# SyncE's order over the experts of a mixture-of-experts layer: gate and up loads ahead of the down load

## The chip, the cores and the metric

The kernel runs on one core of a Trainium2 chip. The metric is the device time of one launch in microseconds: the median of three runs. One more execution was profiled; the rows of the trace and the stretches of time named in the text are of that one, counted from the start of its span.

## What is computed

One layer of a hybrid backbone over 1024 latent tokens and 256 context tokens of width 1024 in float32: a normalized, modulated input goes through four token mixers (latent attention, a long convolution, Fourier mixing, neighbourhood attention), their outputs are gated, merged and projected, and then comes the part that the change touches, a mixture of 16 experts (hidden width 256) of which each token uses two. The reference computes every expert for every token and weighs most of them with zero:

```
def hier_moe(h, w_group, b_group, w_expert, b_expert, w_gate, w_up, w_down):
    ...
    for gi in range(MOE_GROUPS):
        sl = slice(gi * MOE_PER_GROUP, (gi + 1) * MOE_PER_GROUP)
        a = jnp.einsum('td,edf->tef', h, w_gate[sl])
        u = jnp.einsum('td,edf->tef', h, w_up[sl])
        act = jax.nn.silu(a) * u * weights[:, gi, :, None]
        out = out + jnp.einsum('tef,efd->td', act, w_down[sl])
    return out
```

A last RMSNorm closes the kernel.

## The kernel before, in words

Every engine has its own program, and semaphores counted order them. For the mixture, the kernel sorts the 2048 (token, expert) pairs by expert into tiles of 128 rows, each tile of one expert. `expert_of` holds the expert of each tile, `pair_count` the number of tiles divided by two; with these inputs it is 12, so 24 tiles. Two tiles at a time go through two sets of buffers (m = 0 and 1): `slot_x` (the gathered rows), `slot_hT` (transposed), `expert_slots` (gate and up weights, 1 MB each), `w_down` (1 MB), `slot_y`. So a buffer of tile j is used again by tile j+2.

What each engine does for them:

- **SyncE** (SP, lines 471 to 497) loads weights. `load_gate_up` reads the tile's expert number from SBUF and issues two loads, of gate and of up (L474), both counted in `in_expert[m]`; `load_down` issues one (L479), counted in `in_down[m]`. In the loop, SP waits on `pe_au` (gate_up of tile j is done) and loads gate and up of tile j+2, then waits on `pe_down` (both halves of down of tile j are done) and loads down of tile j+2. SP is one program in order: what stands behind a wait is not issued.
- **GpSimd** (POOL, L582 to L586) gathers the 128 rows of tile j+2 by an indirect DMA of 512 KB once TensorE has transposed those of tile j.
- **TensorE** (PE): `gate_up(j)` is 8 products of 128x128 by 128x512 in float32, in the trace 16 matmuls of line L1468 that read `ring` and `branches`, after the waits on `in_expert`, `act_h` and `dve_h`; `rows(j)` is 8 transposes (L1941); `down(j)` is 4 products, 8 matmuls of L1468 that read `arena`, after the wait on `in_down`; `hidden(j)` is 2 transposes (L1961). All matmuls are issued by one helper and have its line. The order is written out:

```
            with pe.Fori(0, pairs - 1) as i:
                for m in range(2):
                    gate_up(i * 2 + (m + 1), 1 - m, i + m)
                    pe.wait_ge(in_slots[m], i * 16 + 32)
                    rows(m)
                    down(i * 2 + m, m, i)
                    hidden(i * 2 + (m + 1), 1 - m)
```

  so with j for the tile of gate_up, a turn is gate_up(j), rows(j+1), down(j-1), hidden(j).
- **ScalarE** (ACT) modulates half of the transposed rows (L823), takes the SiLU (L829) and stores the tile's result of 512 KB to DRAM (L833). **VectorE** (DVE) modulates the other half (L1406), multiplies (L1413), copies the transposed hidden values (L1419) and weighs the two halves of down (L1427).

The semaphores `pe_au`, `pe_x`, `pe_actT` and `pe_down` start at `FREE` (6), so that waits of the first tiles pass. `pe_au` rises by one a tile, `pe_down` by two.

After the loop, rows are gathered back by token (POOL, L605), added to the residual (DVE, L1450 and L1451), normalized (L1459 to L1462) and stored.

Of the kernel before, what the change touches and what calls it, by code (L numbers as in the profile page):

```python
# [38 lines left out]
EXPERTS, HID = 16, 256  # L39
# [4 lines left out]
FREE = 6  # L44
# [34 lines left out]
def hybrid_flow_backbone(nc, out, x, c, ctx, c_ctx, ada_w, ada_b, norm1_g, norm2_g, w_in, mla_q_norm, mla_w_uq,  # L79
# [6 lines left out]
    with stack:  # L86
# [182 lines left out]
        expert_of = ints[:, 34:68]  # L269
# [105 lines left out]
        def _(sp):  # L375
# [92 lines left out]
                sp.wait_ge(s["dve_x1n"], i + 1)  # L468
                sp.dma_start(rows_dram[i * P:i * P + P, :], x1n[:, i, :]).then_inc(rows_stored, 16)

            def load_gate_up(j, m):
                e = sp.value_load(expert_of[0:1, bass.ds(j, 1)], min_val=0, max_val=EXPERTS - 1)  # L472
                for n, w in enumerate((moe_w_gate, moe_w_up)):
                    sp.dma_start(expert_slots[:, m, :, n * HID:n * HID + HID],  # L474
                                 w[0, bass.ds(e, 1)].rearrange("e (t p) f -> p (e t) f", p=P)).then_inc(in_expert[m], 16)
                return e

            def load_down(e, m):
                sp.dma_start(w_down[:, m, :, :], moe_w_down[0, bass.ds(e, 1)].rearrange("e (t p) d -> p (e t) d", p=P))\  # L479
                  .then_inc(in_down[m], 16)  # L480

            sp.wait_ge(s["dve_table"], 1)
            sp.wait_ge(s["pe_out"], 3 * TT)
            sp.wait_ge(rows_stored, 16 * (TT + 2))
            for m in range(2):
                sp.sem_inc(y_stored[m], 16)
                load_down(load_gate_up(m, m), m)
            pairs = sp.value_load(pair_count, min_val=8, max_val=16)  # L490

            with sp.Fori(0, pairs - 1) as i:
                for m in range(2):
                    sp.wait_ge(s["pe_au"], i * 2 + m + 1 + FREE)
                    e = load_gate_up(i * 2 + m + 2, m)
                    sp.wait_ge(s["pe_down"], i * 4 + 2 * m + 2 + FREE)
                    load_down(e, m)

            for i in range(TT):
                sp.wait_ge(s["dve_fin"], i + 1)  # L500
# [965 lines left out]
        def _(pe):  # L1466
# [285 lines left out]
            for g in range(10):  # L1752
                if g >= 4:
                    pe.wait_ge(s["act_nqk"], g - 3)
                    pe.wait_ge(s["dve_nqk"], g - 3)
                _, lo, n = na_group(g)
                col = (g % 2) * P + (0 if g < 4 else BW)
                for k in range(KT):
                    last = mm(bank(g % 4, 0, n), w[:, k, col:col + P], hT[:, k, lo:lo + n], k == 0, k == KT - 1)
                last.then_inc(s["pe_nqk"], 1)  # L1760
# [147 lines left out]
            for m in range(3 * TT):  # L1908
                t, (_, w) = m % TT, OUT_PASSES[m // TT]
                if t == 0:  # L1910
                    pe.wait_ge(s["in_w_out"], 16 if m == 0 else 32)
                if m >= 8:
                    pe.wait_ge(s["dve_x1"], m - 7 if m < 20 else m - 3)
                for k in range(KT):
                    last = mm(out_bank(m, w.shape[-1]), merged[:, k, t * P:t * P + P], w[:, k, :], k == 0, k == KT - 1)
                last.then_inc(s["pe_out"], 1)
                if m == 2 * TT:
                    pe.wait_ge(s["in_router"], 64)
                if m >= 2 * TT:
                    follow(t)  # L1920
# [167 lines left out]
```

## Time and profile before

| what | value |
|---|---|
| runs, median of 3 (lowest to highest) | 2067.07 us (2065.03 to 2071.69) |
| the profiled execution's own time | 2059.41 us |
| its span in the profile | 2057.6 us |
| mean granted TensorE clock | 0.944 of 2.4 GHz |
| PE busy, share of the span | 1825.9 us, 89% |
| DVE, ACT, POOL busy | 40%, 18%, 8% |
| HBM read and written | 205.54 and 29.36 MB |
| gate, up, down loads | 24 each, 1024 KB each |
| median from issue to landing: gate, up, down | 9.9, 12.3, 8.4 us |

The 1.8 us between the profiled execution's own time and its span lie around the span. The busy share of PE is an average over many stages; the expert loop is one of them, from about 1647 us (its first loads) to 2008 us (its last matmul). A load is asynchronous: SP is held only while it issues it. The time to landing counts from the issue and includes the time that the load waits behind others in the queue.

### The profile page before, as it was taken

The page shows a single profiled execution, that of the slowest core. Times are in us where ns is not written, and L with a number is a line of the kernel's source. Part 1 is how long each engine was busy: PE and PEld are TensorE (multiplying, and loading weights), DVE is VectorE, ACT ScalarE, POOL GpSimd, SP SyncE. Part 2 cuts the span into 40 slices and gives each one's busy share as a digit, 9 for nine tenths or more (in the row PEclk, how much of TensorE's full clock was granted, in tenths as well). Part 3 has the DMA queues.
Part 4 walks back from the last instruction along what each step waited for, and adds up shares of the span by engine and source line. Part 5 has one row for each costly group of instructions (what it writes and reads, how often), then busy time and mean ns, then how long its engine had stood idle before and what let it go on. Part 6 is the DMA issues. An engine that isn't in the chain of part 4 may idle for free. (4 is left out here: it accounts for less than half of the span.)

```text
span 2057.6 us, 20376 instructions
## 1 busy us (share of the span) xinstructions
PE 1825.9 (89%) x7107; PEld 1173.8 (57%) x7107; DVE 831.7 (40%) x1533; ACT 371.7 (18%) x747; POOL 156.0 (8%) x235
## 2 busy tenths in 40 slices
PE   5789999998899999999999999999999668888880
PEld 1344456445566665978777777777785434434440
DVE  5771343434444432167644434344223422222226
ACT  0422100102322320035300101010004211111112
POOL 3500000000000010034200000000000010000003
PEclk9999999999999999889999999999999788999895
DMA  4350232462000000210121111121261087888776
GB/s 159 148 204 0 82 138 89 151 220 102 1 1 0 0 1 17 65 42 0 44 52 41 51 41 51 31 51 41 74 235 60 22 293 262 302 294 294 261 241 255
DMA packets 142629, 227.22 MB, mean 110 GB/s; under 512 B 10167, under 2 KB 105872, under 8 KB 140401
## 3 DMA queue, kind: packets, MB, share of 16 engines
q1 hardware_dynamic: 133361, 192.96, 28.4%
q0 software_dynamic: 5760, 20.97, 2.9%
q10 hardware_dynamic: 3456, 12.58, 1.5%
q8 instruction: 33, 0.54, 0.1%
q14 instruction: 19, 0.16, 0.0%
HBM read 205.54 MB, written 29.36 MB: 114 GB/s over the span
## 5 line engine op out<-in xcount | busy, mean ns | idle before, releaser
L1468 PE MATMUL psum<-arena 128*128 (+8 forms) x1752 | 318.5, 339 | 32.1 <-DVE arena L1384 8.5
L1468 PEld LDWEIGHTS psum<-arena 128*128 128x128 f32 (+2 forms) x1752 | 243.2, 189 | 103.4 <-issue 67.2
L1468 PE MATMUL psum<-ring,branches 128*128 128x512 f32 x512 | 250.3, 648 | 46.8 <-DMA ring<-in_moe_w_up_dram 43.7
L1468 PE MATMUL psum<-normed_parts,ring_parts 128*128 128x512 f32 x512 | 226.0, 441 | 0.1
L1468 PEld LDWEIGHTS psum<-ring,branches 128*128 128x128 f32 x512 | 104.6, 209 | 175.8 <-issue 173.3
L1468 PE MATMUL psum<-normed_parts,arena_parts 128*128 128x512 f32 x512 | 200.3, 391 | 0.0
L1468 PE MATMUL psum<-ring_parts 128*128 128x512 f32 x512 | 199.5, 390 | 0.0
L1468 PE MATMUL psum<-normed,ring 128*128 128x512 f32 (+1 forms) x416 | 174.2, 581 | 5.4 <-ACT branches L744 2.2
L1468 PEld LDWEIGHTS psum<-normed,ring 128*128 128x128 f32 x416 | 79.4, 191 | 99.5 <-issue 92.0
L1468 PE MATMUL psum<-arena,ring 128*128 128x256 f32 (+1 forms) x384 | 118.2, 470 | 13.4 <-DVE arena L943 6.1
L1468 PE MATMUL psum<-branches,arena 128*128 128x512 f32 x256 | 120.1, 591 | 0.0
L1468 PEld LDWEIGHTS psum<-ring_parts 128*128 128x128 f32 x512 | 96.3, 188 | 33.6 <-issue 15.1
L1468 PEld LDWEIGHTS psum<-normed_parts,ring_parts 128*128 128x128 f32 x512 | 96.2, 188 | 33.3 <-issue 15.3
L790 ACT ACTIVATE arena<-psum 128x512 f32<-128x512 f32 x64 | 38.2, 597 | 420.1 <-PE psum L1468 420.1
L1256 DVE TENSOR_TENSOR arena<-arena,psum 128x512 f32<-128x512 f32 x48 | 33.0, 688 | 198.4 <-PE psum L1468 198.4
L1468 PE MATMUL psum<-ring,arena 128*128 128x512 f32 (+1 forms) x320 | 112.5, 509 | 0.7 <-ACT arena L677 0.7
L1468 PEld LDWEIGHTS psum<-normed_parts,arena_parts 128*128 128x128 f32 x512 | 96.1, 188 | 21.5
L1468 PEld LDWEIGHTS psum<-arena,ring 128*128 128x128 f32 x384 | 75.7, 199 | 55.0 <-issue 38.5
L1413 DVE TENSOR_TENSOR branches<-branches,psum 128x256 f32<-128x256 f32 x24 | 10.1, 421 | 230.2 <-ACT branches L829 230.2
L1468 PE MATMUL psum<-ring,normed 128*128 128x256 f32 (+2 forms) x320 | 85.7, 430 | 2.9 <-DVE branches L1048 2.0
L1468 PE MATMUL psum<-arena,branches 128*128 128x512 f32 x192 | 86.5, 593 | 1.1 <-DVE branches L1419 1.1
L1468 PEld LDWEIGHTS psum<-ring,arena 128*128 128x128 f32 x320 | 60.1, 190 | 45.9 <-issue 41.3
(273 smaller groups left out, 1912.3 us busy)
## 6 DMA issues: line engine op xcount, KB each, us to landing
ring<-in_ada_w_dram SPq DMA_DIRECT2D x12, 2048.0 KB, 9.9
ring<-in_moe_w_gate_dram SPq DMA_DIRECT2D x24, 1024.0 KB, 9.9
ring<-in_moe_w_up_dram SPq DMA_DIRECT2D x24, 1024.0 KB, 12.3
arena<-in_moe_w_down_dram SPq DMA_DIRECT2D x24, 1024.0 KB, 8.4
ring<-in_w_in_dram SPq DMA_DIRECT2D x32, 512.0 KB, 3.9
expert_rows<-branches ACTq DMA_DIRECT2D x24, 512.0 KB, 6.9
ring<-in_forward_basis_dram SPq DMA_DIRECT2D x4, 2048.0 KB, 7.3
ring<-in_inverse_basis_dram SPq DMA_DIRECT2D x4, 2048.0 KB, 7.3
```

Source lines behind the costliest of these rows:

```text
L790: act.activation(gate_sb[:, m % 2, :], bank(m % 4), ACT.Sigmoid).then_inc(s["act_gate"], 1)
L1256: step(dve.tensor_tensor(add, g, p, ALU.mult))
L1413: dve.tensor_tensor(act_tok[:, m, :], silu[:, m, :], bank(m, HID, 2 * HID), ALU.mult)\
L1468: return pe.matmul(dst, lhsT, rhs, start=first, stop=last)
```

## The change

Reading the expert number becomes a function of its own (`expert`), and `load_gate_up` takes the number as `load_down` does. In the prologue, the down load of tile 1 is left out. In the loop over tiles j = 2i + m, SP first reads the experts of tiles j+2 and j+1, then waits on `pe_au` of tile j and issues gate and up of tile j+2 into slot m; then it waits on `pe_down` of tile j-1 and issues the down load of tile j+1 into slot 1-m. So in the order of SP's program gate and up of tile j+2 stand ahead of the down load of tile j+1, where they stood behind it. After the loop one down load is left, of the last tile. No other engine's program changes, and the loads are the same 72.

```
--- before.py
+++ after.py
@@ -468,33 +468,39 @@
                 sp.wait_ge(s["dve_x1n"], i + 1)
                 sp.dma_start(rows_dram[i * P:i * P + P, :], x1n[:, i, :]).then_inc(rows_stored, 16)
 
-            def load_gate_up(j, m):
-                e = sp.value_load(expert_of[0:1, bass.ds(j, 1)], min_val=0, max_val=EXPERTS - 1)
+            def expert(j):
+                return sp.value_load(expert_of[0:1, bass.ds(j, 1)], min_val=0, max_val=EXPERTS - 1)
+
+            def load_gate_up(e, m):
                 for n, w in enumerate((moe_w_gate, moe_w_up)):
                     sp.dma_start(expert_slots[:, m, :, n * HID:n * HID + HID],
                                  w[0, bass.ds(e, 1)].rearrange("e (t p) f -> p (e t) f", p=P)).then_inc(in_expert[m], 16)
-                return e
 
             def load_down(e, m):
                 sp.dma_start(w_down[:, m, :, :], moe_w_down[0, bass.ds(e, 1)].rearrange("e (t p) d -> p (e t) d", p=P))\
                   .then_inc(in_down[m], 16)
-
-
 
             sp.wait_ge(s["dve_table"], 1)
             sp.wait_ge(s["pe_out"], 3 * TT)
             sp.wait_ge(rows_stored, 16 * (TT + 2))
             for m in range(2):
                 sp.sem_inc(y_stored[m], 16)
-                load_down(load_gate_up(m, m), m)
+                e = expert(m)
+                load_gate_up(e, m)
+                if m == 0:
+                    load_down(e, m)
             pairs = sp.value_load(pair_count, min_val=8, max_val=16)
 
             with sp.Fori(0, pairs - 1) as i:
                 for m in range(2):
+                    e_next, e_down = expert(i * 2 + (m + 2)), expert(i * 2 + (m + 1))
                     sp.wait_ge(s["pe_au"], i * 2 + m + 1 + FREE)
-                    e = load_gate_up(i * 2 + m + 2, m)
-                    sp.wait_ge(s["pe_down"], i * 4 + 2 * m + 2 + FREE)
-                    load_down(e, m)
+                    load_gate_up(e_next, m)
+                    sp.wait_ge(s["pe_down"], i * 4 + (2 * m + FREE))
+                    load_down(e_down, 1 - m)
+            e_down = expert(pairs * 2 - 1)
+            sp.wait_ge(s["pe_down"], pairs * 4 + (FREE - 4))
+            load_down(e_down, 1)
 
             for i in range(TT):
                 sp.wait_ge(s["dve_fin"], i + 1)
```

## Rows read from the trace of the kernel before

**Rows 1.** The page's slices of the span, in tenths, 51.4 us each.

```profile
PEclk9999999999999999889999999999999788999895
DMA  4350232462000000210121111121261087888776
```

**Rows 2.** Waits of the engines in 1683 to 1990 us: total us, times, longest.

```profile
PE psum L1468 <- DMA ring<-in_moe_w_up_dram: 41.7, 10, 5.6
```

**Rows 3.** Waits of the SP queue in 1655 to 1990 us.

```profile
SPq L479 <- PE psum L1468: 222.9, 22, 14.8
```

**Rows 4.** The chain of waits over the whole span: start us, us, what.

```profile
1700.69 8.92 PE psum L1468 x16
...
1818.75 9.62 PE psum L1468 x16
1828.37 0.87 PE psum L1941 x8
1829.24 3.45 PE psum L1468 x8
1832.71 0.37 SPq L479
...
1834.47 12.33 DMA ring<-in_moe_w_up_dram
1846.80 0.35 issue
...
1990.36 12.27 PE psum L1468 x24
```

**Rows 5.** Timeline of PE, 1800 to 1836 us; idle time and its releaser in brackets.

```profile
1802.19 7.03 PE L1468 MATMUL psum<-ring,branches 128*128 128x512 f32 x16
...
1813.36 0.38 PE L1961 MATMUL psum<-ident,branches 128*128 128x128 f32 x2
1818.75 9.62 PE L1468 MATMUL psum<-ring,branches 128*128 128x512 f32 x16 [5.01 <-DMA ring<-in_moe_w_up_dram]
```

**Rows 6.** Windows: us, busy us per engine (instructions), PEclk, DMA share, GB/s.

```profile
1802.00:1813.00 11.00, 11.00 (x35) 5.45 (x34) 3.60 (x8) 1.89 (x5) 1.14 (x2) 1.00 0.95 306
1817.00:1823.00 6.00, 4.25 (x5) 1.83 (x6) 0.00 (x0) 0.00 (x0) 0.00 (x0) 0.50 1.04 389
```

**Rows 7.** Line L474 (gate and up): queue time and landing, min/median/max.

```profile
L474 SPq DMA_DIRECT2D ring<-in_moe_w_up_dram x24: 527/2348/5890, 1647.3 to 1978.6; - x24
...
DMA to landing us min/median/max: 5.3/11.1/17.7
```

**Rows 8.** Line L479 (down): queue time and landing, min/median/max.

```profile
L479 SPq DMA_DIRECT2D arena<-in_moe_w_down_dram x24: 372/373/3969, 1647.9 to 1988.2; - x24
...
DMA to landing us min/median/max: 5.7/8.4/14.2
```

**Rows 9.** Windows of the expert loop: drained, restarting, gate and up alone, full, whole.

```profile
1828.00:1832.00 4.00, 4.00 (x16) 2.21 (x15) 2.54 (x6) 1.89 (x5) 1.15 (x2) 1.00 0.00 0
1832.00:1838.00 6.00, 6.00 (x17) 2.75 (x16) 1.08 (x2) 0.00 (x0) 0.00 (x0) 1.00 0.87 228
1853.00:1856.00 3.00, 3.00 (x9) 1.28 (x9) 0.00 (x0) 0.00 (x0) 0.00 (x0) 1.00 1.10 348
1807.00:1825.00 18.00, 12.99 (x33) 6.04 (x32) 3.60 (x8) 1.89 (x5) 1.14 (x2) 0.81 1.06 377
1717.00:1735.00 18.00, 13.86 (x35) 6.37 (x34) 3.60 (x8) 1.89 (x5) 1.15 (x2) 0.81 1.04 368
1683.00:1990.00 307.00, 263.69 (x718) 125.00 (x716) 76.85 (x170) 39.70 (x105) 21.74 (x38) 0.91 0.85 285
```

**Rows 10.** Timeline of PE at the loop's start and at its last gate_up.

```profile
1672.02 7.13 PE L1468 MATMUL psum<-ring,branches 128*128 128x512 f32 x16 [1.02 <-DVE branches L1406]
...
1683.51 7.03 PE L1468 MATMUL psum<-ring,branches 128*128 128x512 f32 x16
...
1990.36 8.82 PE L1468 MATMUL psum<-ring,branches 128*128 128x512 f32 x16 [1.93 <-DMA ring<-in_moe_w_up_dram]
```

## The prediction

> **What bounds the kernel now.** I read the slices of the page first, to see which stretch the edit can reach. The loop over the expert tiles lies in slices 33 to 39 (1646 to 2007 us); there the granted clock stands at 8 to 9 tenths of 2.4 GHz and the DMA line at 7 to 8 tenths [rows 1]. So neither TensorE nor the DMA engines are full on average, though both are near it. I then asked who waits for whom between 1683 and 1990 us, the regular part of the loop. PE waits for one thing of size: the up load, 41.7 us in 10 waits [rows 2]; one more such wait, 1.93 us, stands ahead of the last gate_up [rows 10]. The waits of the SP queue name L479, the wait for `pe_down` ahead of a down load, 222.9 us in 22 times [rows 3]. That does not say that SP is busy; it says that SP stands there while the next gate and up loads are behind it.
>
> The chain of waits shows what this costs [rows 4]. A link is: PE L1468 (gate_up, 9.62 us), L1941 (the transposes of rows, 0.87), L1468 (down, 3.45), then SP's down issue, expert read and gate issue, the up issue at 1834.47, and 12.33 us until the up load lands, after which PE starts again 0.35 us later. The gate and up slots were free when gate_up's last matmul was done, ahead of those 4.3 us of rows and down; and from the end of down (1832.7) to the up issue SP spends another 1.8 us. The link takes 28.4 us here; over ten of them the mean is (1990.36 - 1700.69) / 10 = 28.97 us, for a pair of tiles, so 14.48 us a tile.
>
> Now what a tile costs when nothing is late. In the timeline of PE the tile at 1802.19 has no wait: gate_up takes 7.03 us, and the two matmuls of hidden, which close a tile, begin at 1813.36, so that the next gate_up could start at 1813.6. It starts at 1818.75, after 5.01 us idle, and its sixteen matmuls take 9.62 us [rows 5]. From there to the end of down at 1832.71 are 13.96 us, less the 2.59 us of slower matmuls 11.37. The granted clock says why it was slow: 1.00 (2.4 GHz) in 1802 to 1813, 0.50 (1.2 GHz) in 1817 to 1823, a stretch that begins while PE is idle [rows 6]. Each late load is paid twice, in idle time and in clock. I take **11.38 us a tile** for PE.
>
> **The change, part by part.** The loop still issues the same three loads a tile, and PE's order is untouched.
>
> First, gate and up of tile j+2. They stood behind `pe_down` of tile j-1; they now follow `pe_au` of tile j at once. That takes 4.3 us of PE work and 1.8 us of SP work off the front, less 0.5 us for the gate issue and the step to the up issue: the load starts some 5.6 us earlier. Is that enough? PE wants the data 2 x 11.38 = 22.76 us after gate_up(j) started; gate_up takes 7.0, SP's part 0.7, PE's start after landing 0.35. So 14.7 us are left from the up issue to its landing. Gate and up loads land in a median of 11.1 us, 17.7 at most [rows 7], with a 1 MB down load just ahead of them in the queue; it is now behind. So latency alone lets PE run without waits, and only the longest landing would not fit.
>
> Second, the down load of tile j+1. Its trigger is the same (`pe_down` of tile j-1), but 2 MB of gate and up now stand ahead of it on the SP queue and in the DMA rings. It has 22.76 - 3.45 = 19.3 us from the trigger to down(j+1). Down loads land in 8.4 us (median) and 14.2 (longest) [rows 8]. The 2 MB take 5.6 us at 377 GB/s and have run for 3.7 us at the trigger, so they add 1.9 at most; an up issue held for its longest, 5.89 us [rows 7], ends 2.2 us after the trigger. 14.2 + 1.9 + 2.2 = 18.3 us, under 19.3. I cost this at nothing; its cover is 1.0 us at the worst and 9 at the median, and beyond it each late us is paid once a pair.
>
> Third, the rest goes together. Both expert reads (0.4 us of SP each) go ahead of the wait; SP has issued the down load some 6 us before the next gate_up ends, and that hides them. ACT's stores and POOL's gathers are on queues of their own and keep their triggers; they come closer together, as all does. The down load of tile 1 leaves the prologue and comes behind gate and up of tile 2; its use is twenty us later: nothing. The down load issued after the loop has the trigger that it had: nothing.
>
> **What is late next: the DMA engines.** Three loads of 1024 KB, a gather and a store of 512 KB make 4.19 MB a tile. At the loop's mean of 285 GB/s that is 14.7 us, the present pace; but the engines stand still in 1828 to 1832, and run at 228 GB/s in the six us after that. Where they have a queue they hold 377 and 368 GB/s over 18 us, with gathers and stores among the loads [rows 9]. 4.19 MB at 377 is 11.1 us, at 368 it is 11.4. With the loads issued one behind another the queue hardly drains, so I take the rate of the full stretches. PE at 11.38 and the DMA engines at 11.1 to 11.4 are all but tied; for two servers so close I add 0.15 us a tile, a choice (half of the spread of the two DMA figures).
>
> A page speaks against this. The Trainium skill, "DMA: Bandwidth & Descriptors", Specifications, gives about 358 GB/s as one core's limit from HBM; by that figure a tile needs 11.7 us and the gain is an estimated 4 us smaller than mine. The trace holds 368 to 377 over 18 us with one core at work [rows 9], so it does not agree, and my terms use the rows.
>
> **The sum.** Twenty tiles between the first and the last late start: 20 x (14.48 - 11.38) = 62.0 us. The first late start itself: gate_up(2) began at 1683.51 [rows 10], so gate_up(3) could at 1694.9 instead of 1700.69: 5.8 us. The last gate_up, 8.82 us, back at 7.03: 1.8 us. Together 69.6, less 21 x 0.15 = 3.2: **66.5 us**. What follows the loop (some 50 us of DVE and gathers) the edit does not touch: 0. The profiled execution took 2059.41 us and would take 1992.9. The median of the three runs, 2067.07, is 7.7 us above it; I subtract from that: 2000.5 us.
>
> **The rivals.** (A) *The DMA engines become the bound, at less than the rate of the full stretches.* For it: in 1853 to 1856, where only 1 KB pieces of gate and up run, they give 348 GB/s [rows 9]; at that rate throughout a tile is 12.05 us, 21 x 0.52 = 11 us less gain, 2011.5. If dips like today's stayed (285 GB/s over the time that is not idle, with 3 us idle of 28.97, 318 GB/s), it is 13.2 us a tile, 21 x 1.67 = 35 us less gain, 2035.5. Waits would come back then, and 1.93 us of idle was enough for the slow clock ahead of the last gate_up, where 1.02 us in the prologue was not (8.82 against 7.13 us) [rows 10]. Against it: the full stretches hold gate, up, down, gathers and stores in about the loop's proportion. Middle 2022. (B) *No change.* The loads do not start earlier, since SP is still held in an issue when gate_up ends. The longest held issues, 5.89 for up and 3.97 for down [rows 7, 8], and 0.37 for gate are 10.2 us of the 11.38; they would have to reach about 14.5 to hold the present pace: 2067. (C) *Slower: the down load lands late.* Its place is down(j+1) on PE. A pair cannot be shorter than its landing, from the trigger, plus 3.8 us; it decides from 19 us, and the kernel is slower than before only from 25.2 us on (28.97 - 3.8). Landing, held up issue and held down issue at their maxima add to 14.2 + 5.9 + 4.0 = 24.1. At 30 us a pair takes 33.8, 10 x 4.8 = 48 us more: 2115. No row reaches it.
>
> **The numbers.** Forecast 0.74 (its own range 1993 to 2007: 69.6 us off the lowest run and 2 to spare, 65 off the highest), A 0.21, B 0.02, C 0.01, and 0.02 for the unseen, half of it slower. About 0.3 % or 6 us is what a measurement can tell from no change. Faster 0.96, same 0.02, slower 0.02. The range is 1993 to 2024: the forecast and half of A.
>
> **What would show it.** Right: starts of gate_up 11.4 to 11.6 us apart for odd and even tiles alike; PE's wait for the up load under 5 us in all; the granted clock at 1.00 from 1683 on; DMA above 360 GB/s over the loop; gate and up ahead of down on the SP queue, the gate issue 0.2 to 0.3 us after gate_up ends; the last gate_up at about 1925 instead of 1990. Wrong: PE waiting 1 us or more at each tile with DMA at 320 to 350 (A); gate issues over 3 us after gate_up ends (B); PE waiting for a down load (C).

## The result, and the profile after

The new order takes 1992.2 us (median of four runs, 1989.5 to 1996.5); the kernel before took 2067.16 in the runs beside it. The ratio is 0.9636, 95 % interval 0.9611 to 0.9662. The profiled execution took 1989.5 us with a span of 1987.7, against 2059.41 and 2057.6: 69.9 us less. So the medians are 75 us apart and the two profiled executions 70; which of them is nearer to the size of the change is taken up in the experiments.

The slices of the page that answer to [rows 1] (49.7 us each now; PEclk in tenths of full speed, DMA the busy share of the engines):

```profile
PEclk9999999999899999969999999999999987999995
DMA  4460132252200000220022112121126108999977
```

The loop runs from slice 34 (its first loads are issued at 1645.6 us) to slice 39. In its inner slices, 35 to 38, clock and DMA both stand at 9; in [rows 1] the DMA line stood at 7 to 8 there. In slice 34 the loop starts with its first, slow gate_up, and in slice 39 the last gate and up loads have landed before PE is done.

The timeline of PE, against [rows 10]: the first three gate_ups of the regular part, the last one, and the last matmuls of the loop.

```profile
1682.34 7.03 PE L1474 MATMUL psum<-ring,branches 128*128 128x512 f32 x16
...
1693.73 7.03 PE L1474 MATMUL psum<-ring,branches 128*128 128x512 f32 x16
...
1705.13 7.03 PE L1474 MATMUL psum<-ring,branches 128*128 128x512 f32 x16
...
1921.67 7.03 PE L1474 MATMUL psum<-ring,branches 128*128 128x512 f32 x16
...
1933.53 3.70 PE L1474 MATMUL psum<-arena,branches 128*128 128x512 f32 x8 [1.18 <-DVE branches L1425]
```

Starts are 11.39 and 11.40 us apart, for odd and even tiles alike. From gate_up(2) to gate_up(23) they are 239.33 us for 21 tiles, 11.397 each; before, 306.85 us (1683.51 to 1990.36). None of the sixteen-matmul groups has a bracket with a wait for a load; PE waited 43.7 us for the up load before. The last wait in the loop, for DVE, was there before as well.

The chain of waits of one turn, against [rows 4]:

```profile
1693.90 6.87 PE psum L1474 x16
1700.77 0.87 PE psum L1947 x8
1701.64 3.44 PE psum L1474 x8
1705.08 0.22 PE psum L1967 x2
```

There is no SPq and no DMA in it. PE L1474 (the helper's line, six further down than L1468) follows L1947, L1474 and L1967, its own earlier work.

The queue of SP over one turn (start, time held in the issue):

```profile
1796.42 1.04 SPq L480 DMA_DIRECT2D arena<-in_moe_w_down_dram  x1
1803.51 0.37 SPq L476 DMA_DIRECT2D ring<-in_moe_w_gate_dram  x1
1803.98 0.53 SPq L476 DMA_DIRECT2D ring<-in_moe_w_up_dram  x1
1807.82 0.37 SPq L480 DMA_DIRECT2D arena<-in_moe_w_down_dram  x1
```

gate_up starts at 1796.31 in this stretch and ends at about 1803.3; the gate issue comes at 1803.51, 7.2 us after the start, the up issue at 7.7, and the down load of the next tile at 1807.82, when down is done. The engines' window over the regular part, and the page's list of issues (median us from issue to landing) and the line of the down load, against [rows 7, 8, 9]:

```profile
1683.00:1922.00 239.00, 239.00 (x714) 116.57 (x713) 75.48 (x169) 39.61 (x105) 21.73 (x38) 1.00 1.02 362
```

```profile
ring<-in_moe_w_gate_dram SPq DMA_DIRECT2D x24, 1024.0 KB, 8.6
ring<-in_moe_w_up_dram SPq DMA_DIRECT2D x24, 1024.0 KB, 12.7
arena<-in_moe_w_down_dram SPq DMA_DIRECT2D x24, 1024.0 KB, 11.5
```

```profile
L480 SPq DMA_DIRECT2D arena<-in_moe_w_down_dram x24: 372/900/1640, 1646.7 to 1921.8; - x24
...
DMA to landing us min/median/max: 5.6/11.5/12.6
```

362 GB/s in the mean, where it was 285, and the clock at 1.00 throughout. The up load takes as long to land as before (12.7 us, 12.3 before); the down load takes longer (11.5, 8.4 before), as it is behind 2 MB now. Neither is waited for.

Where the 69.9 us went, from the rows: 67.5 between gate_up(2) and gate_up(23); 13.62 - 11.86 = 1.8 from the last gate_up's start to the last matmuls' (its slow clock); gate_up(2) itself began 1.2 us earlier (1682.34 against 1683.51), which the edit did not cause by anything that the profile shows; and the part after the loop took 0.6 us more; together 69.9.

### The profile page after: what moved, and what is told of

Its sections match the earlier page's. It is cut to its first block and busy times, and to the rows that moved or that the text cites. A ratio compares the mean times of both kernels' runs of the same rounds, so it can differ in the third digit from the quotient of the medians.

```text
span 1987.7 us, 20481 instructions
## 1 busy us (share of the span) xinstructions
PE 1800.1 (91%) x7107; PEld 1165.1 (59%) x7107; DVE 831.8 (42%) x1533; ACT 371.4 (19%) x747; POOL 156.5 (8%) x235
## 5 line engine op out<-in xcount | busy, mean ns | idle before, releaser
L1474 PE MATMUL psum<-arena 128*128 (+8 forms) x1752 | 318.4, 339 | 31.9 <-DVE arena L1390 8.5
L1474 PEld LDWEIGHTS psum<-arena 128*128 128x128 f32 (+2 forms) x1752 | 243.2, 189 | 103.1 <-issue 67.0
L1474 PE MATMUL psum<-ring,branches 128*128 128x512 f32 x512 | 226.6, 598 | 3.1 <-DVE branches L1412 3.1
L1474 PE MATMUL psum<-normed_parts,ring_parts 128*128 128x512 f32 x512 | 226.0, 441 | 0.1
L1474 PE MATMUL psum<-normed_parts,arena_parts 128*128 128x512 f32 x512 | 200.3, 391 | 0.0
L1474 PE MATMUL psum<-ring_parts 128*128 128x512 f32 x512 | 199.5, 390 | 0.0
L1474 PE MATMUL psum<-normed,ring 128*128 128x512 f32 (+1 forms) x416 | 173.9, 580 | 5.4 <-ACT branches L750 2.2
L1474 PEld LDWEIGHTS psum<-ring,branches 128*128 128x128 f32 x512 | 96.3, 192 | 115.2 <-issue 112.7
L1474 PEld LDWEIGHTS psum<-normed,ring 128*128 128x128 f32 x416 | 79.4, 191 | 99.2 <-issue 91.7
L1474 PE MATMUL psum<-arena,ring 128*128 128x256 f32 (+1 forms) x384 | 118.4, 471 | 12.4 <-DVE arena L949 5.1
L1474 PE MATMUL psum<-branches,arena 128*128 128x512 f32 x256 | 120.1, 591 | 0.0
L1474 PEld LDWEIGHTS psum<-ring_parts 128*128 128x128 f32 x512 | 96.3, 188 | 33.6 <-issue 15.1
L1474 PEld LDWEIGHTS psum<-normed_parts,ring_parts 128*128 128x128 f32 x512 | 96.2, 188 | 33.3 <-issue 15.3
L1474 PE MATMUL psum<-ring,arena 128*128 128x512 f32 (+1 forms) x320 | 112.5, 509 | 0.7 <-ACT arena L683 0.7
L1474 PEld LDWEIGHTS psum<-normed_parts,arena_parts 128*128 128x128 f32 x512 | 96.1, 188 | 21.5
L1474 PEld LDWEIGHTS psum<-arena,ring 128*128 128x128 f32 x384 | 75.6, 198 | 54.3 <-issue 37.8
L1474 PE MATMUL psum<-ring,normed 128*128 128x256 f32 (+2 forms) x320 | 85.6, 430 | 3.1 <-DVE branches L1054 2.2
L1474 PE MATMUL psum<-arena,branches 128*128 128x512 f32 x192 | 86.5, 593 | 1.2 <-DVE branches L1425 1.2
L1474 PEld LDWEIGHTS psum<-ring,arena 128*128 128x128 f32 x320 | 60.1, 190 | 45.9 <-issue 41.3
## 6 DMA issues: line engine op xcount, KB each, us to landing
ring<-in_moe_w_up_dram SPq DMA_DIRECT2D x24, 1024.0 KB, 12.7
arena<-in_moe_w_down_dram SPq DMA_DIRECT2D x24, 1024.0 KB, 11.5
```

The source lines that it names most:

```text
L1474: return pe.matmul(dst, lhsT, rhs, start=first, stop=last)
```

## The experiments

**The kernel before, again** (no edit).

> The kernel before, unchanged, profiled and timed a second time. The open point is why the difference of the medians (75 us) is larger than that of the two profiled executions (69.9 us). Theory (jitter in the loads): in the old order every late load is on the path, so a run in which loads land a little later is longer; a second profile comes out anywhere from 2059 to 2072 us and what it has above 2059.4 lies in PE's waits for the up load and in the slow clock behind them, more than half of it between 1683 and 1990 us. Rival (offset elsewhere): the excess lies outside the expert loop, and PE's waits in the loop stay at 43 to 46 us. Ratio to the kernel before 0.998 to 1.002 by both.

Ratio 1.0009 (0.9985 to 1.0033), 2064.13 us. Its profiled execution took 2067.61 us, 8.2 more than the first one. Timeline of PE:

```profile
1683.58 7.03 PE L1468 MATMUL psum<-ring,branches 128*128 128x512 f32 x16
...
1760.76 9.73 PE L1468 MATMUL psum<-ring,branches 128*128 128x512 f32 x16 [4.92 <-DMA ring<-in_moe_w_up_dram]
...
1789.13 8.83 PE L1468 MATMUL psum<-ring,branches 128*128 128x512 f32 x16 [2.71 <-DMA ring<-in_moe_w_up_dram]
...
1818.76 9.75 PE L1468 MATMUL psum<-ring,branches 128*128 128x512 f32 x16 [4.88 <-DMA ring<-in_moe_w_up_dram]
...
1999.69 7.13 PE L1468 MATMUL psum<-ring,branches 128*128 128x512 f32 x16 [1.75 <-DMA ring<-in_moe_w_up_dram]
...
2011.62 3.70 PE L1468 MATMUL psum<-arena,branches 128*128 128x512 f32 x8 [1.14 <-DVE branches L1419]
```

gate_up(2) starts at 1683.58, as in [rows 10] (1683.51), and the loop's last matmuls at 2011.62 instead of 2003.98: 7.6 of the 8.2 us are between them. PE's eleven waits for the up load add up to 49.0 us here, 43.7 in the first trace, and the sixteen matmuls behind them take 2.3 us more in all. Most waits of this trace are near 5 us (nine are above 4 us), while those of the first spread from 1.9 to 5.6 us (six above 4). Most of the long waits come with a longer slow stretch, 9.3 to 9.9 us for sixteen matmuls against 8.8, but the longest wait of the first trace (5.62 us) has 8.92. So the jitter theory holds for these two traces: the old kernel's time depends on how late its eleven loads land. The runs without a trace fit it: the mean clock goes from 0.947 at 2051.7 us to 0.939 at 2070.9 us.

**The order alone.** The edit, in the new kernel's loop (`pe_vec` is a semaphore that nothing waits for any more; its increments only separate the wait from the read):

```
-                    e_next, e_down = expert(i * 2 + (m + 2)), expert(i * 2 + (m + 1))
                     sp.wait_ge(s["pe_au"], i * 2 + m + 1 + FREE)
-                    load_gate_up(e_next, m)
+                    sp.sem_inc(s["pe_vec"], 1)
+                    load_gate_up(expert(i * 2 + (m + 2)), m)
                     sp.wait_ge(s["pe_down"], i * 4 + (2 * m + FREE))
-                    load_down(e_down, 1 - m)
+                    sp.sem_inc(s["pe_vec"], 1)
+                    load_down(expert(i * 2 + (m + 1)), 1 - m)
```

> The new order of loads and waits, but each expert number is read behind its wait as in the kernel before (gate issue some 1.2 us after gate_up ends instead of 0.2). Theory (trigger): the gate and up loads have about 2 us to spare, so 1 us later changes nothing: 11.4 us a tile, no PE wait for the up load, ratio 0.962 to 0.967. Rival (reads): taking the reads off SP's path is a large part of the gain: 11.7 us a tile or more, ratio above 0.97.

1990.83 us, ratio 0.967 (0.9619 to 0.9722): the whole gain. The tiles are 11.40 us apart with no wait for a load, though the gate issue comes 7.93 us after gate_up's start instead of 7.21. The place of the reads made no measurable difference in the new order.

**The reads alone.** In the kernel before, both expert numbers of a pair are read at the head of the turn:

```
             with sp.Fori(0, pairs - 1) as i:
+                experts = [(expert(i * 2 + 2),), (expert(i * 2 + 3),)]
                 for m in range(2):
                     sp.wait_ge(s["pe_au"], i * 2 + m + 1 + FREE)
-                    e = load_gate_up(i * 2 + m + 2, m)
+                    e = load_gate_up(experts[m], m)
```

> The old order, but both expert numbers of a pair are read at the head of the turn, so the read between the down load and the gate load of the odd tile is gone. Theory (trigger): only SP's 0.9 us leave the serial path of a pair, 10 x 0.9 = 9 us, a pair takes 28.1 us, ratio 0.994 to 0.997. Rival (reads): 25 us or more are gained, ratio below 0.988.

2063.82 us, ratio 1.0014 (0.9992 to 1.0036): no gain that could be measured, and both theories had asked for one. The queue of SP, and the link of the chain that follows:

```profile
1831.78 0.37 SPq L483 DMA_DIRECT2D arena<-in_moe_w_down_dram  x1
1832.40 0.37 SPq L478 DMA_DIRECT2D ring<-in_moe_w_gate_dram  x1
1832.87 4.71 SPq L478 DMA_DIRECT2D ring<-in_moe_w_up_dram  x1
```

```profile
1832.87 15.20 DMA ring<-in_moe_w_up_dram
```

The up issue comes 1.09 us after the down issue, where it came 1.76 after it, but its landing is 15.20 us later; the late loads of the first trace landed in 11.4 to 15.1 us. Counted from the down issue the up load lands after 16.3 us here (1831.78 to 1848.07), after 16.2 in the profile of the kernel before repeated (1832.85 to 1849.00), after 16.2 at the long waits of the first trace (1802.16 to 1818.40) and after 14.1 at a short one (1832.71 to 1846.80). Over all eleven late loads the mean from the down issue to the landing is 15.5 us here, and 15.2 and 15.7 us in the two traces of the kernel before. So the earlier issue did not bring an earlier landing; in the turn shown the up issue was held 4.71 us in place of 2.5. Why the DMA engines take up the 3 MB at this pace once their queue has drained was not separated further.

**Ahead of the down load, but at the old trigger.**

```
-                    sp.wait_ge(s["pe_au"], i * 2 + m + 1 + FREE)
-                    load_gate_up(e_next, m)
                     sp.wait_ge(s["pe_down"], i * 4 + (2 * m + FREE))
+                    sp.sem_inc(s["pe_vec"], 1)
+                    sp.wait_ge(s["pe_au"], i * 2 + m + 1 + FREE)
+                    load_gate_up(e_next, m)
                     load_down(e_down, 1 - m)
```

> Gate and up stand ahead of the down load as in the new order, with the reads ahead of the waits, but both wait for pe_down of tile j-1, the trigger of the old order. Theory (trigger): the loads start 4.3 us later than in the new kernel; against the old one 1.3 us of SP work and the 2.8 us of the down load are off the path, so a pair takes 24 to 26 us, PE waits for the up load at every second tile or at every tile, ratio 0.972 to 0.985. Rival (place in the queue): being ahead of the down load is what counts, 22.8 us a pair, ratio 0.962 to 0.967.

2007.35 us, ratio 0.9741 (0.9694 to 0.9788), in the range of the trigger theory. Timeline of PE:

```profile
1792.01 7.13 PE L1475 MATMUL psum<-ring,branches 128*128 128x512 f32 x16 [1.86 <-DMA ring<-in_moe_w_up_dram]
...
1803.51 7.03 PE L1475 MATMUL psum<-ring,branches 128*128 128x512 f32 x16
...
1815.86 7.13 PE L1475 MATMUL psum<-ring,branches 128*128 128x512 f32 x16 [0.79 <-DMA ring<-in_moe_w_up_dram]
...
1827.35 3.17 PE L1475 MATMUL psum<-ring,branches 128*128 128x512 f32 x7
```

A pair takes 23.9 us here, waits are 0.4 to 1.9 us at every second tile, 10.4 us in all, and the clock stays at its upper level through them. So of the 70 us some 55 come already at the old trigger, with the place ahead of the down load. The earlier trigger brings the last 15, but the large delay below shows that these 15 are not the price of a later issue alone.

**A small, a middle and a large delay.** In the new loop, reads of the expert number that are not used (4, 6 and 9 of them) stand between the wait and the gate issue:

```
                     sp.wait_ge(s["pe_au"], i * 2 + m + 1 + FREE)
+                    sp.sem_inc(s["pe_vec"], 1)
+                    for _ in range(4):
+                        expert(i * 2 + (m + 2))
                     load_gate_up(e_next, m)
```

> The new kernel with four idle reads of the expert number (some 0.45 us each) between the wait for pe_au and the gate issue: gate and up start about 1.9 us later than in the new kernel. Theory (slack of some 2 us or more: 14.7 us allowed, landings of 7.1 to 13.7 us seen): PE still waits for nothing, or for under 5 us in all, 11.4 to 11.6 us a tile, ratio 0.962 to 0.969. Rival (the old trigger cost its 5.6 us one for one, no slack): 22 x 1.9 / 2 = 21 us more than the new kernel, ratio above 0.972.

> The same with nine reads: gate and up start about 4.2 us later than in the new kernel, close to the trigger of pe_down, though the down load's place is unchanged. Theory (slack): the delay is past the slack by about 2 us a pair, so PE waits in most pairs for 1 to 3 us: 12 to 40 us above the new kernel, about as the late trigger gave (2003 to 2012 us), ratio 0.970 to 0.980. Rival (no limit from the landing; the DMA engines catch up): as the new kernel, 0.962 to 0.967.

> The new kernel with six idle reads (about 3.4 us later than in the new kernel), between the small delay (2.4 us later, PE waits of 0.3 us at some tiles, landing 12.6 us) and the large one (5.0 us later, hardly a wait, landing 9.7 us). Theory (the landing is mostly time in the queue, so a later issue finds a shorter one): 1990 to 1997 us and a landing between 10 and 12.6 us. Rival (the small delay marks the start of a loss that grows): 2000 us or more. It also shows whether the order small over large is real.

The gate issue comes 9.6 us (four reads), 10.6 us (six) and 12.3 us (nine) after gate_up's start, 7.2 without the delay. Measured, in the same order: 1996.33 us, ratio 0.9696 (0.9662 to 0.9729); 1999.64 us, 0.9695 (0.9654 to 0.9736), two runs near 1994 and two near 2005; 1993.69 us, 0.9677 (0.9647 to 0.9706). The intervals overlap, so no order among the three is shown. The small delay lies between its two theories. The middle one has the landing that its theory asked for (11.0 us in the median), but its time is 2.6 us over the theory's range and just under its rival's, and why its runs fall into two pairs is open. The large one falls to its rival: 5 us later costs some 2 us, no more than the noise. Its SP queue and its PE:

```profile
1810.19 0.38 SPq L476 DMA_DIRECT2D ring<-in_moe_w_gate_dram  x1
1810.77 0.42 SPq L476 DMA_DIRECT2D ring<-in_moe_w_up_dram  x1
```

```profile
1797.93 7.03 PE L1477 MATMUL psum<-ring,branches 128*128 128x512 f32 x16
...
1809.36 7.13 PE L1477 MATMUL psum<-ring,branches 128*128 128x512 f32 x16
...
1820.85 4.46 PE L1477 MATMUL psum<-ring,branches 128*128 128x512 f32 x10
```

The up load is issued at 1810.77, 12.8 us after gate_up at 1797.93, and PE starts with it at 1820.85, 11.49 us after the gate_up ahead of it and so 0.1 us later than in the new kernel; its median landing over the run is 9.7 us, against 12.7 in the new kernel and 12.6 with the small delay. In a queue that stays full, most of a landing is then waiting for what is ahead: issued later, a load finds less of it. The prediction took a landing as a duration that can be added to any issue time, and so did my expectation for this run. What stays open is why the late trigger, whose gate issue comes at 11.7 us, 0.6 us sooner than here, loses 15 us where this run loses 2. What the traces show is that the DMA engines fall back further there: 344 GB/s and a busy share of 0.99 over 1683 to 1910 us, against 363 GB/s and 1.02 here.

**The down load one turn later.** Gate and up of tile j+2 are followed by the down load of tile j (the two last ones after the loop):

```
-                    e_next, e_down = expert(i * 2 + (m + 2)), expert(i * 2 + (m + 1))
+                    e_next, e_down = expert(i * 2 + (m + 2)), expert(i * 2 + m)
                     sp.wait_ge(s["pe_au"], i * 2 + m + 1 + FREE)
                     load_gate_up(e_next, m)
-                    sp.wait_ge(s["pe_down"], i * 4 + (2 * m + FREE))
-                    load_down(e_down, 1 - m)
+                    sp.wait_ge(s["pe_down"], i * 4 + (2 * m + FREE - 2))
+                    load_down(e_down, m)
```

> The new kernel, but the down load of tile j, not j+1, follows gate and up of tile j+2: it is issued some 7.6 us before the end of the next gate_up, one turn later than in the new kernel. It tests the cover of the down load (rival C). Theory: the load has 11.0 us from its issue to down(j), and with 2 MB just ahead it lands after 12 to 13.5 us, as in the late-trigger run; the turn is then (11.95 + L) / 2 = 12.0 to 12.7 us, PE waits for in_moe_w_down at most tiles, 13 to 28 us above the new kernel, ratio 0.971 to 0.978. Rival (down lands in 8 to 9 us as before, whatever stands ahead): no change from the new kernel.

2013.4 us, ratio 0.9776 (0.9746 to 0.9807), 21 us over the new kernel, as the theory said: rival C's wait can be made. Timeline of PE:

```profile
1804.80 3.70 PE L1473 MATMUL psum<-arena,branches 128*128 128x512 f32 x8 [1.55 <-DMA arena<-in_moe_w_down_dram]
...
1808.55 7.03 PE L1473 MATMUL psum<-ring,branches 128*128 128x512 f32 x16
...
1817.10 3.69 PE L1473 MATMUL psum<-arena,branches 128*128 128x512 f32 x8 [0.65 <-DMA arena<-in_moe_w_down_dram]
...
1820.86 7.03 PE L1473 MATMUL psum<-ring,branches 128*128 128x512 f32 x16
```

PE waits for the down load at 17 of the tiles between 1683 and 1990 us, 15.3 us in all; its landing behind 2 MB is 12.2 us in the median. In the new kernel the same load has 19.3 us.

**Half of gate_up, in the new and in the old order.** Both kernels form gate and up from four of the eight blocks of the contracted dimension:

```
-                for k in range(KT):
-                    last = mm(bank(m), slot_hT[:, m, k, :], expert_slots[:, m, k, :], k == 0, k == KT - 1)
+                for k in range(KT // 2):
+                    last = mm(bank(m), slot_hT[:, m, k, :], expert_slots[:, m, k, :], k == 0, k == KT // 2 - 1)
```

> The new kernel with gate_up over four of the eight blocks of the contracted dimension (it leaves out half of the products of gate and up; the loads are whole). PE needs some 3.5 us less a tile at the full clock, so the DMA engines are the bound. It shows how near they are to it in the new kernel. Theory (rate of the full stretches): 370 to 380 GB/s, 11.0 to 11.4 us a tile, the time 0 to 10 us under the new kernel although PE lost 80 us of work. Rival (358 GB/s, the page's share of a core): 11.7 us a tile, 6 us over the new kernel. Second rival (the engines have much room): 10.5 us a tile or less, 20 us or more under it.

1970.55 us, ratio 0.9558 (0.9531 to 0.9586). Window of the loop (columns as in [rows 6]), and the timeline of PE:

```profile
1683.00:1910.00 227.00, 187.19 (x547) 90.70 (x546) 76.23 (x170) 39.63 (x105) 21.73 (x38) 0.93 1.06 382
```

```profile
1801.33 3.69 PE L1474 MATMUL psum<-ring,branches 128*128 128x512 f32 x8 [2.84 <-DMA ring<-in_moe_w_up_dram]
...
1812.22 5.37 PE L1474 MATMUL psum<-ring,branches 128*128 128x512 f32 x8 [2.05 <-DMA ring<-in_moe_w_up_dram]
...
1823.32 3.70 PE L1474 MATMUL psum<-ring,branches 128*128 128x512 f32 x8 [1.20 <-DMA ring<-in_moe_w_up_dram]
```

The DMA engines bound this kernel, at 382 GB/s over 227 us, with the tiles of this stretch 10.8 to 11.1 us apart. From gate_up(2) to gate_up(23) it takes 227.2 us (1682.46 to 1909.63), 10.82 a tile, a little under the 11.0 that I had as the lower end, and 12 us less than the new kernel; the last gate_up, which hides no load, is shorter by 3.4 us as well. So the profiled execution is 15.4 us under the new kernel's and the median 21.6, where I had 0 to 10: the result lies between the theory and the second rival. The floor that the loads set is 10.8 to 11.0 us a tile and PE's work 11.4, so the new kernel is about half a microsecond a tile away from being bound by its loads.

> The kernel before with gate_up over four of eight blocks (it leaves out half of the products of gate and up; loads are whole), the old order's counterpart of the half gate_up run. Theory (the old order is a serial chain of PE work and one landing): a pair loses the slow gate_up's half, 3.5 to 4.8 us, so 10 to 11 x 4.2 = 42 to 50 us under the kernel before, ratio 0.975 to 0.981, and the DMA engines stay under 340 GB/s. Rival (the old order is already held by the DMA engines): under 10 us gained, ratio above 0.995.

2032.5 us, ratio 0.986 (0.9817 to 0.9903): 30 us gained and not 42 to 50. The chain of waits over a pair, and two windows, of the stretch ahead of the down issue (at 1816.38 us) and of the loop:

```profile
1806.19 5.85 PE psum L1468 x8
1812.04 0.87 PE psum L1941 x8
1812.92 3.45 PE psum L1468 x8
...
1818.14 15.19 DMA ring<-in_moe_w_up_dram
...
1833.68 5.76 PE psum L1468 x8
```

```profile
1814.00:1815.00 1.00, 1.00 (x4) 0.48 (x3) 0.53 (x3) 0.46 (x2) 0.94 (x1) 1.00 0.00 0
1683.00:1910.00 227.00, 149.95 (x437) 73.42 (x435) 61.30 (x136) 32.06 (x85) 19.45 (x34) 0.82 0.91 310
```

5.85 us are left of gate_up, but the up load now takes 15.19 us to land, so the link takes 27.5 us (1806.19 to 1833.68), where the mean of 28.97 less 4.2 would be 24.8. PE waits 97.4 us for the up load between 1683 and 1995 us, the clock is down to 0.82. The chain is serial, as the theory has it, but the landing in it is again not a constant: the late up loads land in a mean of 14.9 us, where it was 13.4. Waiting behind older loads does not explain that, as the engines stand still just ahead of the down issue (the first window, busy share 0.00), as they do in the kernel before; the cause is open. Halving gate_up is worth 30 us in the old order, and the new order with the same half is 62 us faster still.

**The new kernel again** (no edit).

> The new kernel, unchanged, against the kernel before in five rounds of the same session. Twenty-six runs of the kernel before have by now a median of 2061.9 us (2051.7 to 2069.3), 5 us under the median of the three runs on which the prediction was based. Theory (a high base): the new kernel comes out at 1990 to 1994 us again, the old one at 2060 to 2064, ratio 0.964 to 0.968, a difference of 68 to 72 us, as the sum without its allowance. Rival (the change is worth 75 us in unprofiled runs): old 2066 us or more, ratio below 0.964.

1991.23 us against 2062.64 us, ratio 0.9648 (0.9618 to 0.9679), a difference of 71.4 us, as the theory had it. The interval overlaps that of the first comparison (0.9611 to 0.9662), so 75 us is not ruled out as the size, but this one and the two profiles agree on 70 to 71. The 35 runs of the kernel before that stand beside the experiments have a median of 2061.96 us (2051.7 to 2070.9).

Of the kernels that compute the whole layer, none was measurably faster than the new one.

## Why the prediction was right, and where it was wrong

The path was right: late up loads set the old pace, and with the new order PE sets it. The SP queue shows gate and up ahead of down, the gate issue 0.2 us after gate_up ends and the up issue 7.7 us after its start. A PE tile is 11.397 us where I took 11.38. The waits for the up load are gone, and with them the slow clock. The three terms of the sum, 62.0 + 5.8 for the loop and 1.8 for the last gate_up, measured 67.5 and 1.8. The down load lands in 11.5 us, at most 12.6, against the 18.3 that I bounded it by; rival C had its cover of 19.3 us, and the run that issues it a turn later shows what lies beyond. Rival B's held issue of up shrank instead (0.53 us in the median). Rival A did not come: over the loop 362 GB/s were moved, and the engines can do 382 (half gate_up).

What the prediction made of the gain is only half right. It let the waits go because "the load starts some 5.6 us earlier" and took the landing as it was in the old kernel. With the large delay the up load is issued 12.8 us after gate_up's start, hardly sooner than in the kernel before (13.4 us behind the gate_up at 1802.19, which ran at the full clock), and yet the waits stay away, as it lands in 9.7 us. So the place ahead of the down load, in a queue that does not drain, carries most of the gain, and the earlier start is largely to spare (only the last 15 us of the late trigger do not fit this, and stay open). The landing of the up load in the new kernel, 12.7 us, used more of the 14.7 us than the 11.1 that the prediction had for it.

The measured 1992.2 us are yet 0.8 us under the range's lower end of 1993, and the point forecast of 2000.5 was 8.3 us too high. Two terms failed, both by their size: the sum was 3.4 us short of the 69.9 measured on the profiled executions, and the other 5 us are the base.

The first is the allowance, "less 21 x 0.15 = 3.2", for two servers that I held to be all but tied. The traces of the new kernel show none of it: PE waits for no load in 21 tiles. The DMA engines need 10.8 to 11.0 us a tile when they set the pace (half gate_up), and the up load has some 2 us of slack (12.7 of 14.7 us) in a queue that shortens when it is issued later (the delays), so that a load that lands 1 or 2 us late is absorbed. PE alone sets the pace, and the term came out at 0.4 us (21 x 0.017).

The second is the base: "I subtract from that", from the median of three runs, 2067.07, and with it the range, "69.6 us off the lowest run and 2 to spare". I took the 7.7 us between the profiled execution and that median as a constant that the new kernel would keep. It was 2.7 us there (1992.2 against 1989.5). This step alone put the result outside the range: its lower end has the full 69.6 us in it, without the allowance, and the same 69.6 taken off the profiled execution's 2059.41 would have been 1989.8. The old kernel's time varies with the number of its long waits, which the repeated profile shows (7.6 of its additional 8.2 us in the loop), and three runs at 2065 to 2072 were all high of a median of 2061.96. Of the 45 later runs of the kernel before only 12 reach 2065.03. That all three of the base did was bad luck, or something of that session that no run here shows. The waits that vary are the ones that the change removes: the new kernel's nine runs lie within 1987.8 to 1996.5 us, a spread of 9 us against 19 for the 35 runs above (one run of the order alone, at 2000.91, lies outside it). That the base of 2067 was made of longer waits is argued from this, not shown, as those three runs have no trace. Against the wider base the sum without the allowance is 2061.96 - 69.6 = 1992.4. The repeated comparison gives 71.4 us, and the profiled executions 69.9.

The page that I weighed, the Trainium skill's "DMA: Bandwidth & Descriptors", Specifications, gives 358 GB/s as a core's share of HBM; by that figure the new loop would be bound by DMA at an estimated 11.7 us a tile. The traces do not agree: 362 GB/s over 239 us at PE's pace and 382 GB/s over 227 us when the loads set it, with one core at work. The Trainium skill, "HBM Reference", Specifications (TRN2), says that a core streaming alone measures well above that share; the two traces are above it too, by 1 and 7 %.

Two of my expectations behind the prediction missed on one point, that a landing is a fixed time behind an issue: the reads alone (nothing in place of 9 us) and the old order with half of gate_up (30 us in place of 42 to 50). The large delay fell to its rival on the same point; there the queue never drained and the landing shrank, while in the two others the engines had stood still and the landing grew, for a reason that stays open. (The middle of rival A, 2022 in the prediction, is 2023.5 by its two figures of 2011.5 and 2035.5; nothing hangs on it.)

## What to carry to other kernels

When an in-order queue issues loads for several buffers, put each load at the wait that frees its own buffer, and order them by who needs the data first; here two loads stood behind a wait of another buffer, and the price was idle time and slow clock, 70 us. Read a landing in a full queue as waiting plus moving: before adding it to a new issue time, ask how much will still be ahead. Nor is it a constant on a queue that has drained: here it ran from 13.0 to 17.6 us, counted from the down issue, for the same three loads. And when a change removes waits whose length varies from run to run, a base of three runs varies with them: work out the gain from one profiled execution, and set the range with the spread of that wait in both directions.

## What the runs showed of the hardware

- The granted clock did not fall at every short wait: before the last gate_up sixteen matmuls took 8.82 us after 1.93 us idle [rows 10], but 7.13 us after 1.75 us in the repeated profile and 7.13 us after 1.86 us with the late trigger.
- On a drained queue the three loads are taken up slowly: 228 GB/s over six us [rows 9] against 382 GB/s over 227 us with the engines always supplied (half of gate_up in the new order), and whether the up load is issued 1.1 or 1.8 us behind the down load, it lands 16.1 to 16.4 us after the down issue at 19 of the 33 late loads of three traces (13.0 to 16.9 us at the others; up to 17.6 us in the old order with half of gate_up).
